# Attention: the row of maxima by DMA, value products in groups of four key tiles, sums on GpSimd, fills two units ahead

### Which function is being tuned?

```python
def block_attention(q, k, v, scale):          # blocks of queries, softmax over all keys
    ...
        s = jnp.einsum('bqgrd,bkgd->bgrqk', qblk, k).astype(jnp.float32) * scale
        p = jax.nn.softmax(s, axis=-1).astype(v.dtype)
        return jnp.einsum('bgrqk,bkgd->bqgrd', p, v)

def trunk_layer(x, mod, l, prm, ctx, ropes):
    ...
    o_a = block_attention(q_a, k_a, v_a, MLA_QK ** -0.5).reshape(b, L, MLA_W) * jax.nn.silu(a_g)
    o_b = ssd_mixer(...)          # state-space scan
    o_c = conformer_mixer(...)    # convolution of width 31
    o_d = block_attention(q_att, k_att, v_att, GQA_HD ** -0.5).reshape(b, L, GQA_W) * jax.nn.silu(d_g)
    out = jnp.concatenate([o_a, o_b, o_c, o_d], axis=-1) @ prm['w_out'][l]
    return x + gate * out, new_ctx
```

### Which lines change?

The maxima of a block no longer go through TensorE: a DMA issued by ScalarE writes them as a row, and a query tile is now every eighth query of the block, so that the row is contiguous. In 96-row blocks the value products come in groups of four key tiles (five at the block's seam) in place of two, the running sums are made by GpSimd, and a fill and its reduction are split in halves of 512 keys. Fills run two units ahead of where they ran. There are six buffers `Pb` for five.

```diff
     NT_Q = QB // P
     DVE_ADDS = list(range(1, NKT))
     NADD = len(DVE_ADDS)
-    NPB = 5
+    NPB = 6
     RM = QK + 1
     def is_mla(h):
...
         dsum, rden = (s.sb(n, [P, NT_Q]) for n in ("dsum", "rden"))
-        mx = s.sb("mx", [P, NT_Q, WIDE + 1])
-        mtm = s.sb("mtm", [P, NT_Q, QK + 1])
-        mtg = s.sb("mtg", [P, NT_Q, 1])
+        mx = [s.sb(f"mx{i}", [P, NT_Q, 2 * WIDE + 1]) for i in range(2)]
+        mneg = s.sb("mneg", [P, NT_Q], F32R)
         Ost = [s.sb(f"Ost{i}", [P, 4, 2 * HD]) for i in range(2)]
         cQ, cK = ([r[:, :].rearrange("r (h t) -> r h t", t=P) for r in spare[2 * i:2 * i + 2]] for i in range(2))
...
+        def wait_added(eng, B, k):
+            if is_mla(B // PER):
+                eng.wait_ge(q["pool_acc_done"], B * NADD + k + START)
+            else:
+                eng.wait_ge(q["acc_done"], (B - NMLA * PER) * NADD + k + START)
+        def add(eng, B, u):
+            sums, k = acc[B % 2], DVE_ADDS.index(u)
+            if k:
+                wait_added(eng, B, k)
+            unit = B * NKT + u
+            prob = Pb[unit % NPB]
+            eng.wait_ge(q["exp_done"], unit + 1 + START)
+            if u == 1:
+                if B >= 2:
+                    eng.wait_ge(q["den_turned"], 2 * B - 2 + START)
+                ins = eng.tensor_tensor(sums[:, :], Pb[(unit - 1) % NPB][:, :], prob[:, :], ALU.add)
+            else:
...
+            ins.then_inc(q["pool_acc_done" if is_mla(B // PER) else "acc_done"], 1)
+        AHEAD = 2
+        def in_halves(B):
+            return 1 <= B < NMLA * PER
+        def filled(B, r):
+            return B * NKT + r + (min(B, NMLA * PER) - 1) * NKT * (B > 0) + (r if in_halves(B) else 0)
+        def ahead(B, u):
+            r = u + AHEAD
+            to = (B + 1, r) if r < NKT else (B + 2, r - NKT)
+            return to if to[0] < NSB else None
+        def sums_at(h):
+            return (4, 8) if is_mla(h) else (3, 5)
+        def output_at(h):
+            return (10, 12) if is_mla(h) else (9, 12)
+        def tile_queries(rows, b, t):
+            return rows[:, b * QB + t:(b + 1) * QB:NT_Q]
         @block.sync
...
                     summed(pool.tensor_tensor(t_[0][rows, hs, :], t_[0][rows, hs, :], t_[1][rows, hs, :], ALU.add))
             for h in range(2, NH):
+                for B in range((h - 2) * PER, (h - 1) * PER):
+                    for u in DVE_ADDS:
+                        if is_mla(B // PER):
+                            add(pool, B, u)
                 pool.wait_ge(q["st_done"], (h - 1) * PER * NKT + START)
+                pool.wait_ge(q["mrow_ready0"], 16 * h + START)
                 if h in (NMLA, NMLA + 1):
                     zero(pool.memset(K2[h % 2][0:HD, :].bitcast(F32), 0.0))
                     pool.memset(K2[h % 2][0:1, :].bitcast(F32), 1.0).then_inc(q["ones_set"], 1)
...
-                    pe.wait_ge(q["red_done"], B * NKT + r + START)
+                    pe.wait_ge(q["red_done"], filled(B, r) - (in_halves(B) and (B, r) > (1, 0)) + START)
                 if r == 0:
                     for i in range(NT_Q):
-                        t = i // 2 + i % 2 * (NT_Q // 2)
-                        q0 = b * QB + t * P
+                        t = i if in_halves(B) else i // 2 + i % 2 * (NT_Q // 2)
+                        if in_halves(B) and i == NT_Q // 2:
+                            mm.then_inc(q["p1_done"], 1)
+                            pe.wait_ge(q["red_done"], filled(B, r) + START)
                         if is_mla(h):
-                            qt, kt = Q1[par][0:QK, q0:q0 + P], K1[par][0:QK, LAT:KEYS]
+                            qt, kt = tile_queries(Q1[par][0:QK, :], b, t), K1[par][0:QK, LAT:KEYS]
                         elif t < NT_Q // 2:
-                            qt, kt = Q1[par][0:HD, q0:q0 + P], K1[par][0:HD, LAT:KEYS]
+                            qt, kt = tile_queries(Q1[par][0:HD, :], b, t), K1[par][0:HD, LAT:KEYS]
                         else:
-                            qt, kt = Q2[par][HD:P, q0:q0 + P], K1[par][HD:P, LAT:KEYS]
+                            qt, kt = tile_queries(Q2[par][HD:P, :], b, t), K1[par][HD:P, LAT:KEYS]
                         mm = pe.matmul(out[:, t * P:(t + 1) * P], qt, kt, start=True, stop=True)
                 else:
                     t, w = divmod(r - 1, WIDE)
-                    q0 = b * QB + t * P
                     for c in range(2):
+                        if in_halves(B) and c:
+                            mm.then_inc(q["p1_done"], 1)
+                            pe.wait_ge(q["red_done"], filled(B, r) + START)
                         k0 = w * 1024 + c * 512
                         if is_mla(h):
-                            qt, kt = Q1[par][0:QK, q0:q0 + P], K1[par][0:QK, k0:k0 + 512]
+                            qt, kt = tile_queries(Q1[par][0:QK, :], b, t), K1[par][0:QK, k0:k0 + 512]
                         elif c == 0:
-                            qt, kt = Q1[par][0:HD, q0:q0 + P], K1[par][0:HD, k0:k0 + 512]
+                            qt, kt = tile_queries(Q1[par][0:HD, :], b, t), K1[par][0:HD, k0:k0 + 512]
                         else:
-                            qt, kt = Q2[par][HD:P, q0:q0 + P], K1[par][HD:P, k0:k0 + 512]
+                            qt, kt = tile_queries(Q2[par][HD:P, :], b, t), K1[par][HD:P, k0:k0 + 512]
                         mm = pe.matmul(out[:, c * 512:(c + 1) * 512], qt, kt, start=True, stop=True)
                 mm.then_inc(q["p1_done"], 1)
...
-            def max_row(B):
-
-                mt, rows = (mtm, QK + 1) if is_mla(B // PER) else (mtg, 1)
-                pe.wait_ge(q["negm_ready"], B + 1 + START)
-                for t in range(NT_Q):
-                    mm = pe.transpose(p1[0:rows, t * P:(t + 1) * P], mt[:, t, :], K.ident[:, :])
-                mm.then_inc(q["mrow_done"], 1)
...
+            def fill_ahead(B, u):
+                to = ahead(B, u)
+                if not to:
+                    return
+                h, b = divmod(to[0], PER)
+                if to[1] == 0 and b == 0:
+                    for part in range(2):
+                        pe.wait_ge(K.qk_loaded[h % 2][part], loads(h, part))
+                    if h in (NMLA, NMLA + 1):
+                        pe.wait_ge(q["ones_set"], h + 1 - NMLA + START)
...
                 fill(0, r)
-            max_row(0)
+            for r in range(AHEAD):
+                fill(1, r)
             pe.wait_ge(K.qk_loaded[0][1], loads(0, 1))
             pe.wait_ge(q["ones"], 2 + START)
             for B in range(NSB):
                 h, b = divmod(B, PER)
                 last = B == NSB - 1
-                pe.wait_ge(q["mrow_ready"], B + 1 + START)
...
-                    for part in range(2):
-                        pe.wait_ge(K.qk_loaded[(h + 1) % 2][part], loads(h + 1, part))
-                    if h + 1 in (NMLA, NMLA + 1):
-                        pe.wait_ge(q["ones_set"], h + 2 - NMLA + START)
+                if is_mla(h):
+                    for u in range(NKT):
...
+                        if B * NKT + u >= 2:
+                            pe.wait_ge(q["exp_done"], B * NKT + u - 1 + START)
+                        scores(B, u)
+                        if modulate and u % 2 == 0:
+                            products(B, u)
+                        if B and u == 4:
+                            if modulate and B == 1:
+                                pe.wait_ge(q["m_row_ready"], 4 + START)
+                            elif modulate and B == 2:
+                                pe.wait_ge(q["grown_ready"], 4 + START)
+                            turn_sums(B - 1, 0)
+                        if B and u == 8:
+                            turn_sums(B - 1, 1)
+                        if B and u == 9:
+                            turn(B - 1)
+                        if B and u == 1:
+                            for v in range(NKT - 5, NKT):
+                                pv(B - 1, v)
+                        elif u in (5, 9, 13):
+                            for v in range(u - 5, u - 1):
+                                pv(B, v)
+                    continue
                 for u in range(0, NKT, 2):
-                    if not last:
-                        fill(B + 1, u)
+                    fill_ahead(B, u)
                     for v in range(u, min(u + 2, NKT)):
-                        if B * NKT + v >= 2:
-
-                            pe.wait_ge(q["exp_done"], B * NKT + v - 1 + START)
+                        pe.wait_ge(q["exp_done"], B * NKT + v - 1 + START)
                         scores(B, v)
                     if last and u == 4:
                         context_scores()
...
             def row(B):
                 h, b = divmod(B, PER)
-                act.wait_ge(q["mrow_done"], B + 1 + START)
+                act.wait_ge(q["negm_ready"], B + 1 + START)
                 at, to = (QK, Q1) if is_mla(h) else (0, Q2)
```

(131 more changed lines are left out.)

### What did one profiled run look like?

How to read it: one execution, slowest core, us unless ns; L and a number is a source line. 1 busy time by engine, 2 the same in 40 slices (tenths; PEclk the granted TensorE clock), 3 DMA queues, 4 the chain that set the end, 5 groups by cost and what they waited for, 6 DMA issues and landing times. The chain is left out here.

```text
span 3814.3 us, 49890 instructions
## 1 busy us (share of the span) xinstructions
PE 3554.9 (93%) x17665; PEld 2513.4 (66%) x17665; DVE 2912.8 (76%) x5064; ACT 1500.2 (39%) x3094; POOL 175.0 (5%) x263
## 2 busy tenths in 40 slices
PE   6999999698999999989969999996989999999899
PEld 5988788465555545448869887884656555544587
DVE  4549978786778798967745498897877777999676
ACT  4631134491344344441156311344924434444311
POOL 0000000001000000001000000000010000000010
PEclk8999999797999999999989999997979999999899
DMA  7535468517320223124555454685142221220243
GB/s 245 195 140 177 163 187 218 131 36 215 99 67 24 46 50 64 25 78 155 171 153 194 141 179 163 190 216 126 36 88 50 67 57 32 60 46 13 89 170 136
DMA packets 335489, 447.37 MB, mean 117 GB/s; under 512 B 127200, under 2 KB 265856, under 8 KB 318624
## 3 DMA queue, kind: packets, MB, share of 16 engines
q1 hardware_dynamic: 318048, 322.28, 27.8%
q0 software_dynamic: 17216, 122.17, 12.1%
HBM read 290.46 MB, written 153.90 MB: 117 GB/s over the span
## 5 line engine op out<-in xcount | busy, mean ns | idle before, releaser
L2373 ACT ACTIVATE attn_Pb<-attn_ST 128x1024 f32<-128x1024 f32 x544 | 547.6, 1027 | 849.3 <-PE attn_ST L2228 501.7
L2399 DVE TENSOR_REDUCE attn_mx<-attn_p 128x1 f32<-128x1024 f32 x496 | 605.5, 1221 | 214.0 <-PE attn_p L2156 207.8
L2455 DVE TENSOR_TENSOR attn_acc<-attn_acc,attn_Pb 128x1024 f32<-128x1024 f32 x480 | 583.9, 1216 | 24.0 <-ACT attn_Pb L2373 23.0
L2242 PE MATMUL attn_OT<-attn_Pb,attn_V 128*64 128x512 f32 x2176 | 536.6, 607 | 0.0
L1080 DVE SCALAR_TENSOR_TENSOR gate_GY<-gate_win,w_in_fw,gate_GY 128x1096 f32<-128x1096 f32 x240 | 310.8, 1352 | 0.4
L2242 PEld LDWEIGHTS attn_OT<-attn_Pb,attn_V 128*64 128x64 f32 x2176 | 127.9, 136 | 223.6 <-issue 179.2
L619 PE MATMUL chan_b<-w_in_turned,w_in_hi 128*128 128x256 f32 x896 | 257.2, 287 | 17.6 <-DVE chan_hl L835 12.8
L620 PE MATMUL chan_b<-w_in_turned,w_in_lo 128*128 128x256 f32 x896 | 254.3, 284 | 0.0
L621 PE MATMUL chan_b<-chan_hl,w_in_hi 128*128 128x256 f32 x896 | 253.1, 283 | 0.0
L1044 PE MATMUL gate_b<-w_in_hi,w_in_turned 128*128 128x512 f32 x544 | 217.2, 399 | 17.9 <-PEq L378 17.9
L2639 PE MATMUL out_pY<-ahead_hi,out_oTh 128*128 128x512 f32 x544 | 221.0, 406 | 0.0
(11 more groups left out here) (398 smaller groups left out, 7182.4 us busy)
## 6 DMA issues: line engine op xcount, KB each, us to landing
w_in_turned<-scratch_HT POOLq DMA_DIRECT2D x66, 1024.0 KB, 5.4
scratch_HT<-w_in_turned SPq DMA_DIRECT2D x34, 512.0 KB, 3.3
scratch_HT<-chan_hl SPq DMA_DIRECT2D x34, 512.0 KB, 4.8
scratch_G<-gate_GT SPq DMA_DIRECT2D x34, 512.0 KB, 3.1
out_G<-scratch_G SPq DMA_DIRECT2D x30, 512.0 KB, 4.9
scratch_QM<-head_QST SPq DMA_DIRECT2D x34, 384.0 KB, 3.7
scratch_KM<-head_KST SPq DMA_DIRECT2D x34, 384.0 KB, 4.7
w_in_raw<-in_w_in SPq DMA_DIRECT2D x96, 128.0 KB, 3.2
```

The lines of the kernel that those rows point to most:

```text
L2242: mm = pe.matmul(OT[o * HD:(o + 1) * HD, :], V[par][:, kt, :], Pb[unit % NPB][:, o * 512:(o + 1) * 512], start=(kt == 0), stop=(kt == NKT ...
L2373: act.activation(Pb[unit % NPB][:, :], ST[unit % 2][:, :], ACT.Exp).then_inc(q["exp_done"], 1)
L2399: ins = dve.tensor_reduce(mx[:, t, w:w + 1], made[:, :], AX.X, ALU.max)
L2455: ins = dve.tensor_tensor(sums[:, :], sums[:, :], prob[:, :], ALU.add)
```

### How long did it take before?

| What | Measured |
|---|---|
| time, median of three (lowest to highest) | 3809.81 us (3808.9 to 3810.7) |
| the profiled execution: its time, its span | 3816.07 us, 3814.3 us |
| busy over the span | PE 3554.9 us (93%), DVE 2912.8 (76%), ACT 1500.2 (39%), POOL 175.0 (5%) |
| attention of the first layer | from about 906 us to 1,690 us |
| a 64-row block (from the reduction at 1387.28 us to that at 1431.21 us) | 43.93 us |
| 1410 to 1480 us (64-row blocks): busy of 70 us | PE 69.18, DVE 62.72, ACT 32.18; granted clock 1.00 |
| 1130 to 1200 us (96-row blocks): busy of 70 us | PE 69.19, DVE 53.42, ACT 28.99; granted clock 1.00 |
| score matmuls of one form, two, start to start in a 96-row block (1110.17 to 1110.63 us) | 0.46 us |
| value matmuls of one key tile, start to start (1108.20 to 1108.63 us) | 0.43 us |
| weight load of a fill in 96-row blocks, mean of 256 | 0.188 us |

### Faster or slower?

New time over old: 1.0025, so close to no change.

The kernel became a little slower: 3820.37 us, median of 13 runs (3813.55 to 3825.41), against 3809.94 us before (3807.68 to 3815.77). The ratio is 1.0025, 95% interval 1.0017 to 1.0034. The prediction was 3,744 us.

What follows compares the result with a forecast made beforehand. TensorE was taken to set the pace of attention, so block savings become kernel savings: 16 x 3.0 + 16 x 1.3 = 69 us gave 3,741 us, taken as 3,744; range 3,712 to 3,805 us.

Steps and rivals of the forecast that it cites:

- the sum of 69 us: Attention blocks on TensorE: 16 96-row blocks save 3.0 us each and 16 64-row blocks 1.3 us each.
- the strongest argument against itself: Fills: every-eighth-query loads take 0.38 us, not 0.19, adding about 5 us a block; kernel 3,900 us; chance of slower 0.16.
- Transposes out, value products in larger groups: TensorE's path: dropping the maxima's transposes saves about 1.5 us a block, fewer value groups 1.6 us a 96-row block.
- the transposes: Maxima on TensorE: eight transposes of 1.12 us and the waits around them, about 1.5 us saved in each block.
- the switching: TensorE between score and value matmuls: ten value groups become four or five, saving 1.6 us a 96-row block.
- the forecast held the gain to 1.4 us: 64-row blocks: adds stay on VectorE; 17 reductions and 16 adds fill 41 us, limiting the gain to some 1.4 us.
- The row of maxima by DMA is hidden: Row of maxima: its DMA starts two units, some 4 us, before the row is needed, so it should be hidden.
- GpSimd keeps up with the running sums: Sums of 96-row blocks: at most 2.54 us for 1,024 elements on GpSimd, under a unit's 2.9 us.

### Why was the prediction wrong?

Forecast were 3,744 us, measured 3820.37, against 3809.94 before. The main cause, shown: a query tile became every eighth query, and the weight loads of the coarse product that gives the maxima (the fill) grew from 0.18 or 0.19 us to between 0.31 and 0.33 us. With consecutive queries and the rest as changed (the maxima then belong to other queries, so the run counts for its time alone), the kernel took 3752.55 us; the step of eight alone, put into the kernel before, cost 84.5 us. What the change gains otherwise, 58 us, is less than the 68 us that the step costs.

- **The step that failed: the sum of 69 us put the loads' step of eight queries at nothing.** The prediction had it only as the strongest argument against itself, with 0.38 us a load, the load setting the pace of every fill, and 160 us in all. The longer loads came, at less than half that price (68 us), and with the gain beside them. They do not set the pace of every fill; the traces show these cases. Between other score matmuls of 96 rows the load of 0.33 us is almost hidden: a fill takes 0.48 us in place of 0.46. Behind value products or transposes it starts with its matmul, and the fill takes 0.71 us in place of 0.58. In the first fill of a 96-row block, eight matmuls of 128 columns, it sets the pace: 1.75 us in place of 0.95. In 64-row blocks a fill takes 0.56 us in place of 0.42. The whole block grows by 2.2 us with 96 rows and by 2.5 us with 64 (with the step less without: 51.78 less 49.58, 45.13 less 42.65); 16 times each is 75 us, between the medians it is 68.
- **Transposes out, value products in larger groups: right.** Forecast were 3.0 us a 96-row block and 1.3 a 64-row block; with consecutive queries the blocks took 49.58 and 42.65 us, 3.25 and 1.28 under the kernel before. The two shares, 1.5 us for the transposes and 1.6 us for the switching, were not measured apart. In the 64-row block the number is in part luck: the forecast held the gain to 1.4 us because VectorE had 41 us of work there, but 41 us under a block of 43.93 us leave 2.9. What held the block at 42.65 us is open.
- **The row of maxima by DMA is hidden: right within a layer, not at its start.** In the median it lands 1.9 us after issue, but in the first block of the two layers after 7.8 and 7.0 us (8.3 and 7.9 with consecutive queries). Other transfers took 99.8% of the DMA engines' time then (899 to 911 us; 88.2% from 2810 to 2822 us); that they are the cause is not shown. With consecutive queries, the time from the first maxima to the first exponential was 12.46 and 12.07 us in the two layers (12.03 and 11.20 with the step), 8.16 and 8.17 before. These 8 us were not in the sum, and are more than half of the 14 us between 16 x (3.25 + 1.28) = 72 us and the 58 us by which that kernel beat the one before. Something is lost in the first layer's early blocks too: from its first maxima to its fifth the kernel with consecutive queries needed 9.3 us less than the one before, in the second layer 17.7 us less; why is open.

The start of the second layer with consecutive queries: the maxima, the issue of the row's DMA (it lands 7.9 us later), TensorE's next matmuls with the idle time ahead, and the first exponential; then the maxima and the first exponential in the kernel before:

```profile
2771.09 0.18 DVE L2497 TENSOR_REDUCE attn_mneg<-attn_mx 128x8 fp32r<-128x24 f32 x1
2771.30 0.51 ACTq L2402 DMA_DIRECT2D first_Q<-attn_mneg  x1
...
2779.37 1.19 PE L2214 MATMUL attn_p<-first_K,first_Q 96*128 96x512 f32 x2 [4.71 <-issue]
2780.36 1.05 PE L2274 MATMUL attn_ST<-attn_Q,first_K 96*128 96x512 f32 x2
...
2783.16 1.02 ACT L2455 ACTIVATE attn_Pb<-attn_ST 128x1024 f32<-128x1024 f32 x1 [46.27 <-PE attn_ST L2278]
```

```profile
2801.69 0.18 DVE L2407 TENSOR_REDUCE attn_mtm<-attn_mx 128x8 f32<-128x24 f32 x1
...
2809.86 1.02 ACT L2373 ACTIVATE attn_Pb<-attn_ST 128x1024 f32<-128x1024 f32 x1 [4.86 <-PE attn_ST L2228]
```

- **GpSimd keeps up with the running sums: right.** An add takes 2.41 us, forecast at most 2.54, in units (one tile of 128 keys each) of 3.05 us. The prediction gave the move to GpSimd no worth of its own in the sum. Yet the larger value groups need it: with the sums back on VectorE the changed kernel took 3886.85 us, 66 more. The timeline shows why: an add and two reductions take VectorE 2.33 us a unit where TensorE, between two value groups, needs 1.87.

### What carries over to other kernels?

A layout that suits a DMA can cost every engine that reads the tile afterwards: before a stationary operand is taken with a step, compare the load's time with the matmul that should hide it, and look for the places (behind matmuls of another kind, or in short matmuls) where nothing hides it. Here a step of 8 bytes cost next to nothing (3752.93 us in one run, with consecutive queries 3752.55) and one of 32 bytes took back the whole gain. And where an engine's work is bunched, check the others against the pace inside the bunch (1.87 us a unit of TensorE here), not against the mean of the block (3.05 us).

### What did the runs show of the hardware?

A weight load of 128 columns of 4 bytes took 183 to 188 ns with consecutive columns, 191 to 195 ns with columns 8 bytes apart, and 309 to 326 ns with columns 32 bytes apart. The Trainium skill, "SBUF — State Buffer", in the section "Door 1: The DMA port swizzle", says that SBUF has lines of 16 bytes, that accesses keep full bandwidth as long as at least two fall into one line, and that every access that goes on to a new line pays. The three loads agree with it; a step of 16 bytes was not run.

A VectorE operation with two operands in SBUF slowed down beside GpSimd's sums. The split of the output weights, 16 of them, by shape, in the changed kernel and in the changed kernel with the sums back on VectorE:

```profile
L2535 DVE TENSOR_TENSOR ahead_lo<-w_in_raw,ahead_hi 128x1024 fp32r<-128x1024 f32 x16 | 33.7, 2104 | 0.0
...
L2531 DVE TENSOR_TENSOR ahead_lo<-w_in_raw,ahead_hi 128x1024 fp32r<-128x1024 f32 x16 | 19.5, 1219 | 0.0
```

Without GpSimd's sums the same took 1,219 ns, and 1,220 in the kernel before. The reductions of 512 keys, which read PSUM, took 684 ns with the sums on either engine. The Trainium skill, "GPSIMD Engine Reference", section "Specifications", has the two engines share their SBUF interfaces, with contention where a VectorE instruction has two SBUF inputs; the trace agrees.
